# A decoder layer on eight cores: other layouts for bias and compression inputs, a second queue for the result, another order on TensorE

## The edit

The bias line is computed with the distances on the partitions and stored with the four tiles innermost (in pieces of 16 bytes); it is then read back as one piece of 8 KB for each partition, and VectorE reads it with a stride of four elements. The compression inputs keep the eight shifts innermost, so that the copies between partition halves are pieces of 1 KB, and TensorE reads them with a stride of eight elements. On TensorE, the products of chunk 0 are taken by high and low part; values(2) and project(1) are each split around other work; the fourth transpose after the first layer norm moves behind the first products of query(0); warm products move near the end. VectorE copies one transposed query of the first group, and one copy ahead of the first pick is gone. The second half of the result is stored by ScalarE's queue.

```diff
-KEEP_WARM_FIRST, KEEP_WARM = 13, (5, 4, 8, 2)
+KEEP_WARM_FIRST, KEEP_WARM = 13, (5, 4, 8, 20)
...
+    by_tile = bias[:].rearrange("p i t -> p (i t)").rearrange("p (t i) -> p i t", i=TILES)
-    cmp_in = sb("cmp_in", [P, 2, PAIRS_IN_BLOCK, BLOCKS])
+    cmp_in = sb("cmp_in", [P, 2, 2, BLOCKS, SHIFTS])
-    cmp_stage = sb("cmp_stage", [P, 2, SHIFTS, CMP_COLS])
+    cmp_stage = sb("cmp_stage", [P, 2, CMP_COLS, SHIFTS])
...
+    def qT_out(i, side):
+        return (first_qT, 1) if (i, side) == (0, 1) else (qpT_sb, SIDES * i + side + (i == 0))
...
-                sp.dma_start(first_half(kv, group)[rows(1 - group)], cmp_stage[rows(group), kv]).then_inc(cmp_moved, 16)
+                sp.dma_start(first_half(kv, group)[rows(1 - group)].rearrange("p n i -> p (n i)"),
+                             cmp_stage[rows(group), kv].rearrange("p n i -> p (n i)")).then_inc(cmp_moved, 16)
...
-        for half, cols in enumerate(LN2_PIECES):
-            sp.dma_start(out[:, cols], res2[rows(half)]).then_inc(out_saved, 16)
+        sp.dma_start(out[:, LN2_PIECES[0]], res2[rows(0)]).then_inc(out_saved, 16)
...
-        act.dma_start(frev_d, frev).then_inc(frev_out, 16)
+        for half in range(2):
+            line = bass.AP(frev_d.tensor, half * TILES * FREV,
+                           [[TILES, LINE_ROWS], [TILES * LINE_ROWS, LINE_BLOCKS], [1, TILES]])
+            act.dma_start(line, frev[:, half].rearrange("p (n i) -> p n i", i=TILES)).then_inc(frev_out, 16)
...
-            skew = bass.AP(frev_d.tensor, half * FREV, [[1, OWN], [2 * FREV, TILES], [1, T]])
-            act.dma_start(bias[rows(half)], skew).then_inc(bias_in, 16)
+            skew = bass.AP(frev_d.tensor, half * TILES * FREV, [[TILES, OWN], [1, TILES * T]])
+            act.dma_start(bias[rows(half)].rearrange("p i t -> p (i t)"), skew).then_inc(bias_in, 16)
...
-            for side in range(SIDES):
+            for side in range(SIDES if i > 0 else 1):
                 cols = slice(side * P, (side + 1) * P)
                 act.wait_ge(qpT_ps, SIDES * i + side + 1)
...
         ln_sqrt(1)
+        act.wait_ge(out_ready, 1)
+        act.dma_start(out[:, LN2_PIECES[1]], res2[rows(1)]).then_inc(out_saved, 16)
...
-        nc.vector.tensor_copy(frev[:, 0:FREV // 2], bank[6][0:HEADS, 0:FREV // 2])
-        nc.vector.tensor_copy(frev[:, FREV // 2:], bank[7][0:HEADS, 0:FREV // 2]).then_inc(frev_sb, 1)
+        for half in range(2):
+            done = nc.vector.tensor_copy(
+                frev[:, half],
+                bank[BIAS_BANK][0:LINE_ROWS, 0:HEADS * LINE_BLOCKS].rearrange("p (n h) -> p n h", h=2)[:, :, half])
+        done.then_inc(frev_sb, 1)
...
-                out=probs[:, br, tile], in0=bank[SCORE_BANKS[s % 4]][:], in1=bias[:, tile], scale=-1.0,
+                out=probs[:, br, tile], in0=bank[SCORE_BANKS[s % 4]][:], in1=by_tile[:, tile], scale=-1.0,
...
-                nc.vector.tensor_copy(first_pair, top_i[:, :, 0])
-                dve.drain()
-                nc.vector.scalar_tensor_tensor(out=first_expert, in0=first_pair[:, 0:1], scalar=float(N_KEYS),
-                                               in1=first_pair[:, 1:2], op0=ALU.mult,
+                nc.vector.scalar_tensor_tensor(out=first_expert, in0=top_i[:, 0, 0:1], scalar=float(N_KEYS),
+                                               in1=top_i[:, 1, 0:1], op0=ALU.mult,
                                                op1=ALU.add).then_inc(first_pick, 1)
...
+        dve.wait_ge(qpT_ps, 2)
+        nc.vector.tensor_copy(qT2[:, 0, P:2 * P], bank[PQT_BANKS[1]][:, 0:P]).then_inc(first_qT, 1)
         top_pairs(0)
...
-            for half in range(2):
-                done = mm(bank[BIAS_BANKS[half]][0:HEADS, 0:FREV // 2], rel_t,
-                          onehot_t[:, half * (FREV // 2):(half + 1) * (FREV // 2)], start=True, stop=True)
+            for n in range(LINE_BLOCKS):
+                done = mm(bank[BIAS_BANK][0:LINE_ROWS, HEADS * n:HEADS * (n + 1)],
+                          onehot_t[:, n * LINE_ROWS:(n + 1) * LINE_ROWS], rel_t, start=True, stop=True)
...
-        for c in range(FIRST_C):
-            for n in range(U_KC, U_KWIN + 1):
+        keys = range(U_KC, U_KWIN + 1)
+        pe.wait_ge(x_hi_done, 1)
+        for n in keys:
+            mm(bank[n][:], w_parts(0, n)[0], x_hi[:, 0], start=True, stop=False)
+        pe.wait_ge(w_lo_done, 1)
+        for n in keys:
+            mm(bank[n][:], w_parts(0, n)[1], x_hi[:, 0], start=False, stop=False)
+        pe.wait_ge(x_lo_done, 1)
+        for n in keys:
+            mm(bank[n][:], w_parts(0, n)[0], x_lo[:, 0], start=False, stop=False)
+        bias_line()
+        for c in range(1, FIRST_C):
+            for n in keys:
                 key(n, c)
-            if c == 0:
-                bias_line()
...
-                    done = mm(bank[HID_BANKS[kv]][rows(half), 0:P], cmp_in[:, kv, i], w[:, at:at + P], start=i == 0,
+                    done = mm(bank[HID_BANKS[kv]][rows(half), 0:P], cmp_in[:, kv, i // SHIFTS, :, i % SHIFTS],
+                              w[:, at:at + P], start=i == 0,
...
-        values(2)
+        values(2, range(KC // 2))
         pe.wait_ge(q_evac, 1)
         for b in range(2):
             done = nc.tensor.transpose(bank[QT_BANK][:, b * P:(b + 1) * P], q_rows[:, b * P:(b + 1) * P], ident)
         done.then_inc(qT_ps, 1)
+        values(2, range(KC // 2, KC))
...
-        project(1)
+        project(1, slice(0, 1))
         pe.wait_ge(pt_cmp, 1)
         outputs_cmp(0)
         outputs_cmp(1)
+        project(1, slice(1, 2))
         pe.wait_ge(nsa_mixed, 1)
...
-        for b in range(4):
+        def turn(b):
             pe.wait_ge(ln_norm, b + 1)
             nc.tensor.transpose(bank[HT_BANKS[b]][:, 0:P], h_half[:, b * P:(b + 1) * P], ident).then_inc(hT_ps, 1)
-        warm(KEEP_WARM[3], WARM_BANK)
+        for b in range(3):
+            turn(b)
...
+                if i == 0 and n == 0:
+                    turn(3)
...
                 if (i, k) == (HG - 1, TOPK - 2 * BATCH):
                     add_summed()
+                    pe.wait_ge(dot_done, TOPK * i + TOPK - 2 * BATCH + 2)
+                    warm(KEEP_WARM[3], LATE_WARM_BANK)
                 add_row(i, k)
-                if i == HG - 1 and TOPK // 4 <= k < TOPK - BATCH:
-                    warm(KEEP_WARM[0] if k < TOPK - 2 * BATCH else 1 if k < TOPK - BATCH - 1 else 6, LATE_WARM_BANK)
+                if i == HG - 1 and TOPK // 4 <= k < TOPK - 2 * BATCH:
+                    warm(KEEP_WARM[0], LATE_WARM_BANK)
+                if i == HG - 1 and TOPK - BATCH <= k < TOPK - 1:
+                    warm(2, LATE_WARM_BANK)
```

More of the change, by code:

```diff
@@ L48 @@
 FREV = T + OWN
+LINE_ROWS = 96
+LINE_BLOCKS = FREV // LINE_ROWS
 ACT_SCALE, W_SCALE = 16.0, 128.0
@@ L83 @@
 STAT_COLS = 256
-BIAS_BANKS, GATE_BANK, Q_BANK, QT_BANK, Z_BANK, ZT_BANK, INV_BANK = (6, 7), 5, 6, 7, 7, 6, 4
+BIAS_BANK, GATE_BANK, Q_BANK, QT_BANK, Z_BANK, ZT_BANK, INV_BANK = 6, 5, 6, 7, 7, 6, 4
 SCORE_BANKS, V_BANKS, HID_BANKS, CMP_KV_BANK, CMP_BANKS = (4, 5, 1, 2), (0, 3), (7, 6), 7, (6, 1)
@@ L129, in layer @@
     rel_t = front[0:N_BUCKETS + 1, FREV:FREV + HEADS]
-    frev = front[0:HEADS, 2 * FREV:3 * FREV]
+    frev = front[0:LINE_ROWS, 2 * FREV:2 * FREV + HEADS * LINE_BLOCKS].rearrange("p (h n) -> p h n", h=2)
     late = c1[:].rearrange("p s d -> p (s d)").bitcast(F32)
@@ L141, in layer @@
     bias = sb("bias", [P, TILES, T])
+    by_tile = bias[:].rearrange("p i t -> p (i t)").rearrange("p (t i) -> p i t", i=TILES)
     h_half, res2 = bias[:, 2], bias[:, 3]
-    cmp_in = sb("cmp_in", [P, 2, PAIRS_IN_BLOCK, BLOCKS])
-    h = cmp_in[:, 0].rearrange("p i n -> p (i n)")
-    cmp_stage = sb("cmp_stage", [P, 2, SHIFTS, CMP_COLS])
+    cmp_in = sb("cmp_in", [P, 2, 2, BLOCKS, SHIFTS])
+    h = cmp_in[:, 0].rearrange("p a n i -> p (a n i)")
+    cmp_stage = sb("cmp_stage", [P, 2, CMP_COLS, SHIFTS])
     own = sb("own", [P, KC, ZT])
@@ L187, in layer @@
     neg_xc = pack_at[:, A_GATES:A_GATES + TILES * CMP_COLS].rearrange("p (i n) -> p i n", i=TILES)
-    probsT_c = cmp_stage[0:N_CMP].rearrange("p k i n -> p (k i n)")
+    probsT_c = cmp_stage[0:N_CMP].rearrange("p k n i -> p (k n i)")
     picks = sb("picks", [P, 600])
@@ L204, in layer @@
     last_u, last_v = small(592, BATCH, dt=U32), small(596, BATCH, dt=U32)
-    first_pair, first_expert = small(588, 2), small(590, 1, dt=U32)
+    first_expert = small(590, 1, dt=U32)
     both_mv, row_mean, row_var, mean_dif = small(550, 3), small(550, 1), small(551, 1), small(552, 1)
@@ L254, in layer @@
     pairing_done = sem("pairing_done")
-    first_pick = sem("first_pick")
+    first_pick, first_qT = sem("first_pick"), sem("first_qT")
     v_pe, v_dve, ffn_done, half_var, averaged, out_ready, out_saved = (
@@ L330, in cmp_places @@
     def cmp_places(kv):
-        two = bank[(U_KC, U_VC)[kv]][:].rearrange("p (n i o) -> p o i n", o=2, i=SHIFTS)
+        two = bank[(U_KC, U_VC)[kv]][:].rearrange("p (n i o) -> p o n i", o=2, i=SHIFTS)
```

(31 more changed lines are left out.)

## The computation

```python
def compress(k_raw, pe, w1, w2):
    n_cmp = (T - CMP_BLOCK) // CMP_STRIDE + 1
    idx = jnp.arange(n_cmp)[:, None] * CMP_STRIDE + jnp.arange(CMP_BLOCK)[None, :]
    blocks = k_raw[:, idx] + pe[None, None, :, None, :]
    flat = blocks.transpose(0, 3, 1, 2, 4).reshape(B, G, n_cmp, CMP_BLOCK * dh)
    return jax.nn.gelu(flat @ w1, approximate=False) @ w2
...
    s = s + head_bias(rel_bucket(dist))      # T5 bias by distance, for every branch
...
def peer(h, wq, subkeys, u, v):
    q = (xf @ wq).reshape(n, PEER_HEADS, 2, PEER_QDIM // 2)
    s1 = jnp.einsum('nhd,kd->nhk', q[:, :, 0], subkeys[0])
    s2 = jnp.einsum('nhd,kd->nhk', q[:, :, 1], subkeys[1])
    ...
    gate = jax.nn.softmax(sc, axis=-1)
    ...
        act = jax.nn.gelu(jnp.einsum('cd,chkd->chk', xc, u[ec]), approximate=False)
        return jnp.einsum('chk,chkd->cd', (gc * act), v[ec])
...
    h = layer_norm(ALPHA * h + mix, ln1_g[l], ln1_b[l])
    ffn = peer(h, peer_wq[l], peer_subkeys[l], peer_u[l], peer_v[l])
    h = layer_norm(ALPHA * h + ffn, ln2_g[l], ln2_b[l])
```

## The kernel as it stood

| | us |
|---|---|
| median of 3 runs | 313.86 (313.6 to 326.9) |
| the profiled execution | 314.6 |
| its span, slowest core | 312.8 |
| spans of the 8 cores | 307.5 to 312.8 |
| TensorE, VectorE, ScalarE, GpSimd busy | 177.1, 196.9, 64.2, 97.0 |

### Profiler output for the unedited kernel

How to read it: one execution, slowest core, us unless ns; L and a number is a source line. 1 busy time by engine, 2 the same in 40 slices (tenths; PEclk the granted TensorE clock), 3 DMA queues, 4 the chain that set the end, 5 groups by cost and what they waited for, 6 DMA issues and landing times.

```text
span 312.8 us, 3282 instructions; the slowest of 8 cores (307.5 to 312.8 us)
## 1 busy us (share of the span) xinstructions
PE 177.1 (57%) x1038; PEld 83.6 (27%) x1038; DVE 196.9 (63%) x455; ACT 64.2 (21%) x162; POOL 97.0 (31%) x95
## 2 busy tenths in 40 slices
PE   6999999999998491440229340044440422407491
PEld 2344767796256340000004100000000000001020
DVE  1664706832046758888888788888874665856523
ACT  3554115633123213121110120200110010110220
POOL 0009923000003730442056532054526406272000
PEclk9799999999999697565577966575555655657697
DMA  7999969999994999999999999999999999999941
GB/s 183 304 338 291 316 163 303 303 332 336 342 352 142 306 294 347 336 335 348 351 339 335 338 338 352 316 324 354 331 355 336 333 342 332 337 351 329 329 192 34
DMA packets 17508, 96.35 MB, mean 308 GB/s; under 512 B 3880, under 2 KB 4137, under 8 KB 7124
## 3 DMA queue, kind: packets, MB, share of 16 engines
q0 software_dynamic: 9808, 67.11, 63.3%
q1 hardware_dynamic: 7030, 27.90, 27.6%
q10 hardware_dynamic: 654, 1.14, 1.6%
HBM read 95.61 MB, written 0.28 MB: 307 GB/s over the span
## 4 chain that ended last, share of the span: by engine, by line
DVE 32%; PE 30%; DMA 19%; issue 10%; DVEq 3%; ACT 2%; POOL 2%; POOLq 0%
DMA c<-in_uv,picks 17%; DVE c L817 13%; DVE c L839 5%; PE bank L1258 4%; PE bank L963 4%; PE bank L965 4%; PE bank L964 3%; PE bank L1030 2%; PE bank L1170 2%; POOL c L934 2%; DMA ab<-in_first 2%; PE bank L1215 1%; PE bank L1085 1%; PE bank L1018 1%; PE bank L1055 1%
## 5 line engine op out<-in xcount | busy, mean ns | idle before, releaser
L934 POOL DMA_INDIRECT ab<-in_uv,picks x40 | 45.4, 1136 | 114.3 <-PE bank L1258 52.9
L1258 PE MATMUL bank<-ab,c 128*64 128x512 f32 x96 | 37.7, 929 | 71.4 <-ACT c L535 71.4
L817 DVE CUSTOM_DVE_ANT_0 c<-ab,cmp_in 128x1024 f32<-128x1024 f32 x44 | 53.9, 1226 | 20.2 <-DMA ab<-in_uv,picks 12.9
L1258 PE MATMUL bank<-c 128*64 128x512 f32 x48 | 20.6, 990 | 43.7 <-ACT c L535 43.7
L1258 PEld LDWEIGHTS bank<-ab,c 128*64 128x64 f32 x96 | 8.3, 196 | 97.7 <-ACT c L535 84.6
L934 POOL DMA_INDIRECT c<-in_uv,picks x20 | 20.9, 1046 | 34.2 <-PE bank L1258 29.3
L817 DVE CUSTOM_DVE_ANT_0 c<-c,cmp_in 128x1024 f32<-128x1024 f32 x20 | 24.5, 1226 | 10.9 <-DMA c<-in_uv,picks 7.7
L528 ACT ACTIVATE picks<-picks 128x4 f32<-128x4 f32 (+1 forms) x17 | 3.5, 206 | 122.5 <-DVEq L819 122.5
L839 DVE SCALAR_TENSOR_TENSOR c<-ab,picks,c 128x1024 f32<-128x1024 f32 x19 | 24.4, 1285 | 2.6 <-issue 0.5
L1258 PEld LDWEIGHTS bank<-c 128*64 128x64 f32 x48 | 4.1, 205 | 56.0 <-ACT c L535 50.3
L1215 PE MATMUL bank<-c,kT 128*64 128x256 f32 x128 | 16.2, 399 | 0.6 <-issue 0.6
(11 more groups left out here) (194 smaller groups left out, 314.5 us busy)
## 6 DMA issues: line engine op xcount, KB each, us to landing
c<-in_units SPq DMA_DIRECT2D x20, 1024.0 KB, 24.2
ab<-in_first SPq DMA_DIRECT2D x8, 512.0 KB, 10.2
ab<-in_units SPq DMA_DIRECT2D x1, 1024.0 KB, 16.0
bias<-bias_line ACTq DMA_DIRECT2D x2, 512.0 KB, 19.5
ab<-in_uv,picks POOLq DMA_INDIRECT x49, 21.4
pack_bt<-in_pack_b SPq DMA_DIRECT2D x1, 466.0 KB, 15.3
own<-in_xown SPq DMA_DIRECT2D x1, 320.0 KB, 13.2
c<-in_uv,picks POOLq DMA_INDIRECT x20, 24.7
```

Source lines behind the costliest of these rows:

```text
L817: nc.vector.tensor_tensor_reduce(out=junk, in0=slot(n)[:, 0], in1=h, scale=1.0, scalar=0.0, op0=ALU.mult, op1=ALU.add, accum_out=dot[:, i, ...
L934: pool.indirect_dma_start(out=slot(n).rearrange("p a d -> p (a d)"), out_offset=None, in_=uv, in_offset=bass.IndirectOffsetOnAxis(ap=first ...
L1258: done = mm(bank[FFN_BANK][rows(half)], diag[:, (at - 1) % DIAGS], slot(n)[:, 1, cols], start=False, stop=(i, k) == LAST)
```

## Forecast, written ahead of the run

The gathers of expert rows, with DMA engines 0.99 busy from 119 to 290 us, were taken as the fixed bound. Ahead of them 3.5, tail 2.7 and result store 0.5 sum to 6.7 us off 313.9: 307.2 us, range 304.0 to 311.5.

## On the chip

New time over old: 1.0658, so slower.

The changed kernel takes 335.64 us (334.67 to 343.21, 10 runs), beside it the kernel before 315.59 us. The ratio is 1.0658, 95% interval 1.0616 to 1.0701: slower by 6.6%, some 20 us.

What follows compares the result with a forecast made beforehand.

Steps and rivals of the forecast that it cites:

- lie off the chain: Bias and compression layouts: said to lie off the chain, with fewer, larger pieces lightening early DMA load; no term in the sum.
- The case against: Ahead of the first pick: strided bias and compression reads add 8 to 10 us, ending near 316 us; no chance given.
- The opening: First products, high half of x first: TensorE starts about 0.8 us sooner; up to 2 us more if the clock keeps.
- The gathers' stretch: Gathers of expert rows, 119 to 290 us: DMA engines 0.99 busy at 339 GB/s; length should stay.
- The tail: Last rows of the weighted sum: with TensorE warm, one or two rows remain after coefficients and last data; 2.7 us sooner.
- The second queue for the result: Result store at the end: two queues save about 0.5 us, the second store no longer issued behind the first.
- the other edits: All edits except the bias part: the whole forecast gain of 6.7 us, from ahead of the gathers, tail and result store.
- the front: Chain ahead of the gathers, mostly on TensorE: small waits filled, 2.5 us without the clock, 4.5 with it, 3.5 likeliest.
- the two splits: Ahead of the gathers: splitting values(2) hides the 0.38 us copy of q and hand-over, project(1) the 0.38 us mix copy.
- the moved warm products: Ahead of the gathers: moving the warm products takes 0.33 us off.

## Review

### Why the prediction was wrong

The prediction was 307.2 us, faster by 6.7. The kernel took 335.64 us, 6.6% slower than before.

**The main cause, and the step that failed.** The prediction said that the bias and compression layouts "lie off the chain; fewer, larger pieces lighten the early DMA load". It looked at the read of the bias, whose pieces grew to 8 KB, and not at the store ahead of it, whose pieces shrank from 2,304 to 16 bytes. So it put this part at nothing. The store grew from 8 pieces to 1,152 and from at most 5.4 us to 30.2 us. ScalarE, which waits for it in order, stood still for 23.2 us and held back the value weights that TensorE needed: TensorE's next stage began 19.3 us late, the first gather 19.8 us late, and the span grew by 19.7. With the bias part alone on the kernel before, the time rose by 6.55%, as with the whole change. With the same bytes stored in 192 pieces of 96 bytes, the store took 7.3 us and the kernel 317.99 us, the time of the kernel before (ratio 1.0007).

**Why the store was slow.** The pieces filled 2.2% of the engines' time. No piece moved in the first 4 us; from 16 to 42.3 us the 72 pieces of each engine then passed at 0.36 us each. The same 1,152 pieces stored again when the engines were quiet passed within 1.3 us, 0.02 us each, and that store took 3.7 to 6.2 us. So a small piece is no work, it waits, and only beside the large pieces of the input loads. The trace lets one see for what. If one takes the distances between any two small pieces, in steps of 0.025 us, the step from 0.300 to 0.325 us stands out with 2,054 pairs against about 1,400 in most of the steps around it, and it does so on all eight cores. A load piece of 8 KB takes 0.309 us and a small one 0.009. That fits an engine that lets one load piece pass between two small ones; which engine a piece ran on is not in the trace, so this much is inferred. The Trainium skill, page "DMA: Bandwidth & Descriptors", section "Queues, rings and completion order", says that an engine goes round its queues and switches after a packet. The trace agrees with the turns: 74 small and 96 large pieces passed on each engine in the 30 us. That page of the Trainium skill calls packets of about 9 to 17 descriptors typical; small pieces directly behind each other are too few for that here, 1,765 pairs within 0.025 us, so the turns were mostly of a single piece.

**Off the chain, but with little slack.** Before, the last bias load was issued at 20.6 us and landed 22.8 us later, at about 43.4 us; the first score used it at 47.3 us. The bias itself thus had some 4 us of slack. Behind ScalarE's wait there was less: the low half of the value weights was ready at 32.5 us, and TensorE took it up at 33.6. Both were used up at once by a store 25 us longer. Moving ScalarE's wait behind its copy of q cured ScalarE's stall and still took 334.48 us (ratio 1.0498), as the bias then came too late by itself: VectorE began its first score at 60.2 us, before at 47.3. What the prediction expected of the larger pieces was right as far as it went: with the 96-byte store the bias loads took 13.1 us (median of two), before 19.5.

**The case against had the right place and the wrong mechanism.** It named strided reads, at 8 to 10 us and 316 us. The strides do cost. VectorE's scores went from 0.69 to 1.11 us each, eight of them 3.4 us, but most of it is off the path: from the start of the queries to the first gather the strided read makes 0.8 us (59.74 us with the bias stored in 96-byte pieces and read at a stride, 58.95 with the bias part put back, medians of eight cores). TensorE's weight loads for the compression went from 137 to 212 ns and each of the two compressions from 3.65 to 4.1 us, 0.9 us together, and these lie on the chain. That is 1.7 us, about a twelfth of the loss. With the 96-byte store the rest of the bias part cost 0.8% against putting it back, 2.5 us, of which the stride explains 0.8; what else makes it up is open.

**The opening.** "Taking the products with the high half first starts TensorE about 0.8 us sooner", and with luck keeps its clock. On the slowest core that came, and more: the products began at 6.90 us instead of 8.12, the clock stayed at 1.00 over the first 14 us (0.88 before), and chunk 0 was done by 9.7 us instead of 12.6. But that core is no measure for the others. Six of the eight cores of the kernel before had a clock of 1.00 there already, and over the eight cores the products begin at a median of 6.70 us instead of 7.02. Also, the bias line now needs its one-hot matrix earlier: with the bias part put back, TensorE waited for it on four of the eight cores, 0.6 to 2.7 us, and on the two with the longest wait the clock between 8 and 35 us was 0.94 and 0.87, on the others 1.00. The queries then began at a median of 36.6 us, before at 37.1.

**The gathers' stretch** was to keep its length: 184.5 us in both kernels.

**The tail.** "About 2.7 us sooner" measured 0.3 us on the slowest core, from the first of the last eight rows to the statistics of the second layer norm (11.53 us instead of 11.86). The rows ahead of the last four were made faster, but the last four wait for their data and then take 5.4 us instead of 3.65, with the warm products between them. The prediction left one or two rows after "the coefficients and the last data", but did not look when the last rows of v land, nor count the warm products between the rows. With the bias part and the late warm products both put back, the cores at a granted clock of 0.72 or more had a median span of 308.8 us, the kernel before beside it 309.9; with the bias part alone put back it was 311.3 against 312.4. The gain is 1.1 us with the new warm products and without them.

**The second queue for the result.** 0.5 us was forecast; from the last statistics to the end it is 6.9 us instead of 7.1, 0.2 us.

**What the other edits are worth together** is 0.73% of the time with the bias part put back (0.9927, interval 0.9901 to 0.9953), 2.3 us where 6.7 were forecast. The time is that of the slowest core; the median span shrank by 1.1 us. The first gather was issued at a median of 95.5 us, in the trace of the kernel before at 96.3, so of the forecast 3.5 us the front brought about 0.8. From the start of the queries to the first gather, where the two splits and the moved warm products lie, it was 58.95 us instead of 59.22, and the strided compression inputs, which cost 0.9 us, are in that: by this estimate these edits brought 1.2 us by themselves. Which of them brings it was not run.

### What to carry to other kernels

When a layout is changed to make a read contiguous, look at the write that feeds it, and count its pieces: bytes tell nothing here, as 18 KB took 30 us. A small transfer beside large ones pays by the piece, here 0.36 us for each piece on an engine, so it should have few. That a transfer is off the chain says only that its slack is above zero: work out when it lands and who uses it next, both its own reader and whatever stands behind the wait in the in-order queue.

### What the runs showed of the hardware that was not expected

- A piece of 16 bytes took 0.36 us beside the input loads (26.3 us for the 72 of an engine) and 0.02 us when the engines were quiet (1.3 us). Some 4 us passed ahead of the first piece in the first case, whether the store had 1,152 pieces or 192.
- VectorE's operation on 512 float32 elements, one operand from PSUM and one from SBUF, took 685 ns with the SBUF operand contiguous and 1,108 ns with a stride of four elements, 16 bytes. The Trainium skill, page "SBUF — State Buffer", section "Door 1: The DMA port swizzle", says that each access that crosses to a new line of 16 bytes pays a penalty; at this stride every element does, and the trace agrees. The same section of the Trainium skill also puts the stride that is free at 4 fp32, which is the stride here; the measured time is 1.6 times as long, so a free stride must be shorter than that in this operation.
- A load of 64 float32 weight columns took 137 ns contiguous and 212 ns with a stride of eight elements. The products beside it hid most of that, not all: 64 loads would add 4.8 us, and the compression with its 64 products took 0.45 us longer.
- On the slowest cores, TensorE's clock stayed at full speed (2.4 GHz) over a pause of 1.27 us in the opening of the changed kernel; in the kernel before, after a pause of 2.06 us, the products from the third on took 0.63 us instead of 0.38, at half clock (1.2 GHz).
